# A two-block transformer layer on one core: experts on half-height slots in two column lanes, with row numbers found by products

## What was changed

- Each expert's rows are padded to slots of 64 rows, at most 96 slots. The slots, in the order of experts, are cut into six streams of 16 slots. Two lanes hold three streams each; a step takes one slot of each lane, so there are 48 steps of 2 x 64 rows.
- Each lane's products use one half of TensorE's columns (`tile_position`), with weights of its own; the two lanes' products alternate.
- Each stream has its own weight buffers. Its weights are loaded by indirect transfers from GpSimd, one row per partition; where the stream's expert is the one it already holds, the row number is out of bounds and nothing is moved.
- The routing stage goes away. The choice of experts is made in the front, block by block on VectorE (`choose`). Counts, places and the expert of each slot are found by small products; the token number of each row by 32 products of two one-hot matrices, accumulated in PSUM, with no scatter and no list in device memory.
- The normalised rows are stored with their columns permuted, so that an expert's weights are contiguous per partition (8 KB). Stores of the results go from SyncE.

```diff
-NT = 2 * NE
+SLOT, NS = 64, 96
...
-                    nc.scalar.activation(xn2, xb[:, b % 4, :], ACT.Copy, scale=sm[:, RSX, 0:1]).then_inc(xn2_ready, 1)
+                    nc.scalar.activation(xn2.rearrange("p (k q) -> p k q", k=KD), xb[:, b % 4, :].rearrange("p (q k) -> p k q", k=KD), ACT.Copy, scale=sm[:, RSX, 0:1]).then_inc(xn2_ready, 1)
...
+                def choose(b):
+
+                    from_last, groups_from_last = g.numbers[:, 0:NE], g.numbers[:, NE:NE + NG]
+                    masked, hit = pick[:, 0, :], pick[:, 1, :]
+                    v.drain()
+                    V.tensor_reduce(best[:, 0:1], g.logits[:, b, 0:NG], AX.X, ALU.max)
+                    v.drain()
+                    V.scalar_tensor_tensor(out=grp[:, 0, :], in0=g.logits[:, b, 0:NG], scalar=best[:, 0:1], in1=groups_from_last, op0=ALU.is_equal, op1=ALU.mult)
+                    v.drain()
+                    V.tensor_reduce(best[:, 1:2], grp[:, 0, :], AX.X, ALU.max)
+                    v.drain()
+                    V.tensor_scalar(grp[:, 1, :], groups_from_last, best[:, 1:2], None, ALU.is_equal)
+                    v.drain()
+                    V.tensor_scalar(grp[:, 0, :], grp[:, 1, :], -1.0, 1e30, ALU.add, ALU.mult)
+                    v.drain()
+                    V.tensor_tensor(masked.rearrange("p (a e) -> p a e", a=NG), g.logits[:, b, NG:].rearrange("p (a e) -> p a e", a=NG),
+                                    grp[:, 0, :].unsqueeze(2).to_broadcast([P, NG, EPG]), ALU.add)
+                    for n in range(2):
+                        v.drain()
+                        V.tensor_reduce(g.top[:, n, b:b + 1], masked, AX.X, ALU.max)
+                        v.drain()
+                        V.scalar_tensor_tensor(out=hit, in0=masked, scalar=g.top[:, n, b:b + 1], in1=from_last, op0=ALU.is_equal, op1=ALU.mult)
+                        v.drain()
+                        V.tensor_reduce(g.first[:, n, b:b + 1], hit, AX.X, ALU.max)
+                        v.drain()
+                        V.tensor_scalar(both[:] if n == 0 else hit, from_last, g.first[:, n, b:b + 1], None, ALU.is_equal)
+                        if n == 0:
+                            v.drain()
+                            V.scalar_tensor_tensor(out=masked, in0=both[:], scalar=-2e30, in1=masked, op0=ALU.mult, op1=ALU.add)
+                    v.drain()
+                    V.tensor_tensor(both[:], both[:], hit, ALU.add)
+                    v.drain()
+                    V.tensor_tensor(g.counts[:, b + 1, :], g.counts[:, b, :], both[:], ALU.add)
...
                         logits(t)
+                        choose(t)
                     if p is not None:
...
-def stage_route(nc, g):
...
-                pool.wait_ge(routed, 1)
-                for n in range(2):
-                    for b in range(NB):
-                        pool.indirect_dma_start(out=g.ids[:, :], out_offset=bass.IndirectOffsetOnAxis(ap=g.route[:, b, n:n + 1].bitcast(U32), axis=0),
-                                                in_=tok[:, b:b + 1], in_offset=None).then_inc(scattered, 16)
-                pool.wait_ge(scattered, 16 * 2 * NB)
...
+    LANES, PHASES = 2, 3
+    STREAMS = LANES * PHASES
+    TURNS = NS // STREAMS
+    STEPS = NS // LANES
+    RING = 3
+    SKIP = 2 * NE * P
+    PLACE, IN_ORDER, STREAM, TURN, LANE, ROW, STEP, OUT = range(8)
...
-        ids = sb("e_ids", [P, NT], U32)
-        tile_ids = sb("e_tile_ids", [P, RING], U32)
+        wgu = sb("e_gateup", [P, STREAMS, 2, KD, FF])
+        wd = sb("e_down", [P, STREAMS, 2, D])
...
-                def load(i, u, uses):
-                    e = sp.value_load(g.tile_expert[0:1, bass.ds(i, 1)], min_val=0, max_val=NE - 1)
-
-                    sp.wait_ge(s["w_free"], i + 1)
-                    for n, w in enumerate((g.w_exp_gate, g.w_exp_up)):
-                        sp.dma_start(wgu[:, u, :, n * FF:(n + 1) * FF], w[0, bass.ds(e, 1)].rearrange("o (k p) f -> p (o k) f", p=P)).then_inc(w_loaded[u], 16)
-                    sp.dma_start(wd[:, u, :, :], g.w_exp_down[0, bass.ds(e, 1)].rearrange("o (k p) n -> p (o k) n", p=P)).then_inc(w_loaded[u], 16)
-                rings(sp, load)
...
+                def load(w, into, t, lane, loaded):
+                    slot = stream(t, lane) * TURNS + t // PHASES
+                    pool.indirect_dma_start(out=into, out_offset=None, in_=w,
+                                            in_offset=bass.IndirectOffsetOnAxis(ap=load_at[:, slot:slot + 1], axis=0),
+                                            bounds_check=NE * P - 1, oob_is_err=False).then_inc(loaded[stream(t, lane)], 16)
+
+                def load_up(t):
+                    if t >= PHASES:
+                        pool.wait_ge(up_done, t - PHASES + 1)
+                        settle(g, pool)
+                    for lane in range(LANES):
+                        for n, w in enumerate((g.w_exp_gate, g.w_exp_up)):
+                            load(w[0].rearrange("e (p k) f -> (e p) (k f)", p=P), wgu[:, stream(t, lane), n, :, :].rearrange("p k f -> p (k f)"), t, lane, gu_loaded)
+
+                def load_down(t):
+                    if t >= PHASES:
+                        pool.wait_ge(down_done, 2 * (t - PHASES) + 2)
+                        settle(g, pool)
+                    for lane in range(LANES):
+                        load(g.w_exp_down[0].rearrange("e (p k) n -> (e p) (k n)", p=P), wd[:, stream(t, lane), :, :].rearrange("p k n -> p (k n)"), t, lane, d_loaded)
+
+                def gather(t):
+                    if t >= RING:
+                        pool.wait_ge(xT_done, t - RING + 1)
+                        settle(g, pool)
+                    pool.indirect_dma_start(out=xg[:, t % RING, :], out_offset=None, in_=g.xn2[:, :],
+                                            in_offset=bass.IndirectOffsetOnAxis(ap=ids[:, t:t + 1], axis=0)).then_inc(gathered[t % RING], 16)
+
+                pool.wait_ge(loads_ready, 1)
+                settle(g, pool)
+                load_up(0)
+                load_down(0)
+                pool.wait_ge(ids_ready, 1)
+                settle(g, pool)
+                gather(0)
+                load_up(1)
+                load_down(1)
+                gather(1)
+                load_up(2)
+                load_down(2)
+                gather(2)
+                for t in range(PHASES, STEPS):
+                    load_up(t)
+                    gather(t)
+                    load_down(t)
...
+                for n in range(2):
+                    pe.wait_ge(found, n + 1)
+                    for b in range(NB):
+                        mm = nc.tensor.matmul(px[:, 1, 0:STEPS], in_row[n][:, b, :], in_step[:, n, b, :], start=(n == 0 and b == 0), stop=(n == 1 and b == NB - 1))
+                mm.then_inc(ids_done, 1)
...
+                def up(t):
+                    for lane in range(LANES):
+                        pe.wait_ge(gu_loaded[stream(t, lane)], 32 * (t // PHASES + 1))
+                    pe.wait_ge(xT_read, t + 1)
+                    if t >= 2:
+                        pe.wait_ge(act_ready, t - 1)
+                    for k in range(KD):
+                        for lane in range(LANES):
+                            mm = nc.tensor.matmul(ph[lane_cols(lane), t % 2, :], xT[:, k, lane_cols(lane)], wgu[:, stream(t, lane), :, k, :],
+                                                  start=(k == 0), stop=(k == KD - 1), tile_position=(0, lane * SLOT))
+                    mm.then_inc(up_done, 1)
...
+                def down(t):
+                    for lane in range(LANES):
+                        pe.wait_ge(d_loaded[stream(t, lane)], 16 * (t // PHASES + 1))
+                    pe.wait_ge(aT_read, t + 1)
+                    for n in range(2):
+                        if t:
+                            pe.wait_ge(y_read, 2 * t - 1 + n)
                         for k in range(2):
-                            mm = nc.tensor.transpose(pa[:, k * P:(k + 1) * P], ac[:, k * P:(k + 1) * P], g.square[:, C_ID, :])
-                        mm.then_inc(s["aT_done"], 1)
-                    if f:
-                        i, u, uses = f
-                        pe.wait_ge(w_loaded[u], 48 * uses)
-                        pe.wait_ge(s["xT_read"], i + 2)
-                        for k in range(KD):
-                            mm = nc.tensor.matmul(ph[:, u % 2, :], xT[:, k, :], wgu[:, u, k, :], start=(k == 0), stop=(k == KD - 1))
-                        mm.then_inc(s["up_done"], 1)
-                        if not isinstance(i, int) or i < NT - 1:
-                            turn_rows(i + 1, (u + 1) % RING, uses + (u + 1) // RING)
+                            for lane in range(LANES):
+                                mm = nc.tensor.matmul(py[lane_cols(lane), n, :], aT[:, k, lane_cols(lane)], wd[:, stream(t, lane), k, n * 512:(n + 1) * 512],
+                                                      start=(k == 0), stop=(k == 1), tile_position=(0, lane * SLOT))
```

(183 more changed lines are left out.)

274 lines of the change are left out of this document (105 added, 169 removed).

## The program it belongs to

```python
def hierarchical_moe(h, w_rg, b_rg, w_re, b_re, w_gate, w_up, w_down):
    tok = h.reshape(-1, D)                                   # 2048 x 1024
    g_prob = softmax(tok @ w_rg + b_rg)                      # 4 groups
    g_w, g_idx = lax.top_k(g_prob, 1)
    e_logits = (tok @ w_re + b_re).reshape(N, N_GROUPS, EXPERTS_PER_GROUP)
    e_sel = e_logits[jnp.arange(N), g_idx[:, 0]]
    e_w, e_idx = lax.top_k(softmax(e_sel), TOP_K)            # two of 8
    e_w = e_w / jnp.sum(e_w, axis=-1, keepdims=True)
    weights = (g_w * e_w)
    expert = (g_idx * EXPERTS_PER_GROUP + e_idx).reshape(-1)
    order = jnp.argsort(expert)
    xs = tok[order // TOP_K]                                 # 4096 rows
    sizes = jnp.bincount(expert, length=N_EXPERTS)
    hg = lax.ragged_dot(xs, w_gate, sizes)                   # 1024 -> 256
    hu = lax.ragged_dot(xs, w_up, sizes)
    ys = lax.ragged_dot(jax.nn.silu(hg) * hu, w_down, sizes) # 256 -> 1024
    ys = ys[jnp.argsort(order)].reshape(N, TOP_K, D)
    return jnp.einsum('nkd,nk->nd', ys, weights)
```

## Baseline

| | |
|---|---|
| median of 3 runs | 5157.28 us (5152.38 to 5159.94) |
| profiled execution | 5163.88 us, span 5162.1 us |
| PE, PEld busy | 4540.5 us (88%), 2789.6 us (54%) |
| DVE, ACT, POOL busy | 2493.8, 1400.4, 528.6 us |
| DMA | 821.97 MB, 159 GB/s over the span |
| granted TensorE clock | 0.929 of full speed, mean |

### One profiled run, no edit

The page is one execution under the profiler, slowest core; times in us unless marked ns, Lnnn a source line. Parts: engine busy times, 40 slices in busy tenths (PEclk is TensorE's granted clock), DMA queues, the critical chain, the costliest instruction groups (busy, mean ns, idle before and its releaser), DMA issues. The chain is left out here.

```text
span 5162.1 us, 62484 instructions
## 1 busy us (share of the span) xinstructions
PE 4540.5 (88%) x21837; PEld 2789.6 (54%) x21837; DVE 2493.8 (48%) x5807; ACT 1400.4 (27%) x2899; POOL 528.6 (10%) x589
## 2 busy tenths in 40 slices
PE   7899998989844999996777999999975889998998
PEld 6555555555522444443443645454533667877775
DVE  5432333232341333332434999999974655542222
ACT  1222333323210111111223740110104667761000
POOL 0000000101012010001113200000011111100010
PEclk9899999999967999998888999999987989999999
DMA  9553545454406999993445434444454222222231
GB/s 319 186 167 127 176 137 174 135 171 140 134 18 227 369 369 367 367 363 138 141 133 164 113 97 129 133 114 113 116 168 143 79 77 77 59 96 84 90 102 57
DMA packets 802312, 821.97 MB, mean 159 GB/s; under 512 B 171960, under 2 KB 646288, under 8 KB 801440
## 3 DMA queue, kind: packets, MB, share of 16 engines
q1 hardware_dynamic: 700976, 647.50, 39.3%
q0 software_dynamic: 24848, 86.67, 4.8%
q10 hardware_dynamic: 76256, 84.76, 4.6%
HBM read 678.44 MB, written 143.53 MB: 159 GB/s over the span
## 5 line engine op out<-in xcount | busy, mean ns | idle before, releaser
L1782 PE MATMUL l_unit<-l_xT,l_w 128*128 128x512 f32 x2048 | 909.0, 593 | 29.3 <-DMA l_xT<-mid_xn3T 29.3
L1782 PEld LDWEIGHTS l_unit<-l_xT,l_w 128*128 128x128 f32 x2048 | 387.2, 190 | 465.6 <-issue 457.6
L1880 DVE TENSOR_SCALAR_CACHE_REDUCE l_work<-l_score,l_trial 128x384 bf16<-128x384 f32 (+1 forms) x434 | 617.3, 1476 | 8.9
L413 PE MATMUL f_ring<-f_win,f_hT 128*128 128x512 f32 x1024 | 483.5, 628 | 16.5 <-DVE f_state L930 9.7
L1361 PE MATMUL e_ph<-e_gateup,e_rowsT 128*128 128x512 f32 x1024 | 454.1, 597 | 4.9 <-DVE e_rowsT L1409 4.9
L413 PEld LDWEIGHTS f_ring<-f_win,f_hT 128*128 128x128 f32 x1024 | 200.4, 201 | 258.0 <-issue 242.9
L1361 PEld LDWEIGHTS e_ph<-e_gateup,e_rowsT 128*128 128x128 f32 x1024 | 191.0, 192 | 222.3 <-issue 220.0
L521 PE MATMUL f_ring<-f_wout,f_trio 128*128 128x512 f32 x512 | 257.1, 660 | 20.7 <-DVE f_trio L887 20.7
L1519 PE MATMUL b_pp<-b_w,b_xT 128*128 128x424 f32 (+1 forms) x512 | 233.8, 620 | 36.8 <-DVE b_xT L1593 36.8
L2230 DVE CUSTOM_DVE_ANT_0 sparse_scores<-sparse_s,sparse_pen 128x512 f32<-128x512 f32 (+3 forms) x320 | 182.9, 608 | 160.5 <-PE sparse_s L128 144.2
L2339 PE MATMUL o_branch<-o_y,w_branches 128*128 128x128 f32 x2048 | 233.3, 276 | 13.6 <-DMA o_gates<-mid_gzT 13.6
(11 more groups left out here) (361 smaller groups left out, 6759.7 us busy)
## 6 DMA issues: line engine op xcount, KB each, us to landing
f_win<-in_w_in SPq DMA_DIRECT2D x64, 2048.0 KB, 8.0
l_w<-in_w_in SPq DMA_DIRECT2D x144, 512.0 KB, 4.0
e_gateup<-in_w_exp_gate SPq DMA_DIRECT2D x64, 1024.0 KB, 8.7
e_gateup<-in_w_exp_up SPq DMA_DIRECT2D x64, 1024.0 KB, 10.9
e_down<-in_w_exp_down SPq DMA_DIRECT2D x64, 1024.0 KB, 13.3
f_win<-in_w_in SPq DMA_DIRECT2D x128, 256.0 KB, 4.1
mid_ys<-e_out ACTq DMA_DIRECT2D x64, 512.0 KB, 7.2
f_wout<-in_w_ada SPq DMA_DIRECT2D x24, 1024.0 KB, 10.1
```

What stands on the lines that cost most here:

```text
L413: mm = nc.tensor.matmul(to[:, :], hT[:, k, :], w[:, k, :], start=(k == 0), stop=(k == KD - 1))
L1782: mm = nc.tensor.matmul(pu[n % 2][:, :], w[:, n % WB, k, :], xT[:, t % 2, k, :], start=(k == 0), stop=(k == KD - 1))
L1880: V.tensor_scalar(unread, score(b), at_least(b), None, op, ALU.add, accum_out=count[:, b:b + 1])
```

## Expected

It took the expert stage as bound by TensorE, busy without a gap, with the DMA engines also full, and routing as leaving TensorE nearly idle. Sum: 65 + 182 - 47 = 200 us saved, 4957 us, range 4885 to 5065.

## Measured

Run time went down by 2.8%.

The changed kernel takes 5009.82 us (median, 5002.01 to 5014.5) against 5158.61 us: ratio 0.9715, 95% interval 0.9699 to 0.9730, 149 us faster. The profiled execution took 5008.31 us, its span is 5006.4 us, 155.7 us less than the span before.

What follows compares the result with a forecast made beforehand.

Steps and rivals of the forecast that it cites:

- Routing without scatter and read-back: Between last logits and first expert product: no scatter or read-back, 50 us in place of 115, 65 us saved.
- Choosing experts block by block on VectorE: In the front: per-block choosing costs about 4 us of VectorE, expected hidden behind the block's last projection.
- Sixteen fewer tiles: Expert stage: 48 steps for 64 tiles of 11.40 us save 182 us, provided both 64-column halves run at once.
- 10 us for changes between full width and column tiles: Expert stage, TensorE: 10 us given back for mode switches.
- 37 us for filling the streams and for rows that queue behind bunched loads: Expert stage: 7 us given back for filling six streams, 30 for row gathers queued behind bunched loads.
- Loading only at a new expert: Expert stage: 37 loads of 3.1 MB for 64, mean demand falling to about five sixths of the DMA rate.
- GpSimd at 9 us a step: Expert stage: GpSimd issues seven transfers a step, about 9 us at the scatters' price, just under the step.
- slower case: Expert stage: halves run in turn, products double, up to 500 us more, near 5450 us; any slowdown given 0.06.

## Review

### Why the prediction was right

The time, 5009.8 us, lies in the forecast range of 4885 to 5065 and on the forecast side, 53 us above the forecast 4957. All the larger misses among its terms fall on one side, so none hid another: the range had room for them. The main cause of the measured gain is the one forecast: two 64-row slots on TensorE's column halves cost nearly what one 128-row tile did, 12.06 us against 11.40, so 48 steps replace 64 tiles, and the expert stage from first to last product fell from 736.6 to 629.3 us, by 107.3. With the two lanes' products issued one lane after the other, and nothing else changed, the kernel took 5208.8 us, slower than before the change. The second cause is the shorter routing, 66.1 us.

Step by step, in the profiled executions:

- **Routing without scatter and read-back, forecast 65 us: held.** From the last logits to the first expert product it takes 49.2 us in place of 115.3, 66.1 less. Thirty-two scatters of 1.3 us and the read-back are gone; two groups of 16 products, 7 us a group, take their place.
- **Choosing experts block by block on VectorE, forecast at 4 us a block and hidden behind TensorE's projections: 4.7 us, and held for all blocks but the last two.** Through the blocks before those, both kernels stand at the same time to 0.04 us (a row at 1439.68 and 1439.72). The last block's choosing lies bare within the 49.2 us of routing. That of the block before it stands ahead of copies that TensorE needs, and TensorE waits 4.16 us for them where it waited 1.38; the last logits come at 1502.9 us in place of 1497.5. Five more profiles with the same front have the last logits at 1501 to 1512 us, so of the 5.4 us only the 2.8 of longer wait are shown to be the choosing's.
- **Sixteen fewer tiles, 182 us, if the halves run at once: held**, because the two lanes' products stand close together in TensorE's order. The trace of the kernel before had shown four 32-column tiles at once on short products; the same held for two 64-column tiles on products of 512 columns.
- **10 us for changes between full width and column tiles: mis-sized, three times too small.** The four changes in a step make it 0.66 us longer than a tile, 32 us over 48 steps. With four more changes (two extra transposes a step, set among the lanes' products and not among full-width work) the step grew by another 0.65 us. The Trainium skill, "TensorEngine Tiling (Array Packing)", Key Properties, says that changing the tiling mode drains TensorE. The trace fits that, with 0.16 us a change here; it shows the price and not the drain itself.
- **37 us for filling the streams and for rows that queue behind bunched loads: 43 us measured.** The stage is 50.4 us longer than 48 undisturbed steps; the tiles of before lost 7 in the same way. The mechanism was the one forecast in the main: 26.7 us of TensorE's waits in the stage were for rows while the DMA engines were 66% busy, so the rows came late without any lack of mean DMA rate. Issuing each step's gather ahead of its weights cut the stage to 598.8 us and the kernel to 4972.1. That edit also issues the gather 5.2 us sooner, so how much of the delay was the queue and how much the late issue stays open.
- **Loading only at a new expert, forecast 37 loads: 35, and needed.** With all 96 slots loaded the kernel took 5216.4 us, the DMA engines full at 421 GB/s.
- **GpSimd at 9 us a step, priced by the scatters: held**, 0.95 us for the gather of 4 KB rows and 0.99 for each of the six loads of 8 KB rows, with 0.30 between two. TensorE's waits name no GpSimd work; what the place of the gather among the seven issues cost is the open point above.

The rest of the shortfall, 12.7 us, lies behind the expert stage, in code that the change leaves alone: from the first projection of the combine stage to the end 2785.5 us against 2772.8 before. Five more kernels with the same instructions from there on took 2770.3 to 2781.4, so this stretch varies by some 11 us without a change, and the 12.7 us are put down to that; no run shows it for certain. The sum: 66.1 - 5.4 + 107.3 - 12.7 = 155.3 of the 155.7 us between the two spans.

The forecast's slower case, halves one after the other at near 5450 us, was mis-sized too. With the lanes in turn the step was 17.31 us and the kernel took 5208.8, since the down products still overlapped in full and gate and up over four records.

### What to carry to other kernels

Two half-height problems can share TensorE's column halves at nearly the price of one, if their products alternate in the instruction order. Count the changes between column tiles and full-width work; putting full-width work together where the dependencies allow it should save some of them, which no run here tried. On one queue, issue what is needed first and is small (the rows) ahead of what is large and can wait (the weights). A rate read from one kind of load (368 GB/s) is not that of another (421), so take it from loads of the same kind.

### What the runs showed of the hardware

- A change between full width and two column tiles cost TensorE 0.16 us, with 512-column float32 products in the tiles and, in part, 128-column transposes at full width.
- Column tiles overlapped in full when their products alternated or took turns in twos (3.59 and 3.64 us for the down products), and mostly not when they took turns in eights (12.22 us for 7.02): there twelve records ran singly, four in pairs with four of the other lane, twelve singly. The Trainium skill, "TensorE: Matmul & The Clock Gate", Part 3, has products start strictly in the order in which they are issued. This trace differs: with eight of one lane issued ahead of eight of the other, the second lane's first record ran beside the first lane's thirteenth of sixteen. How far the reach goes with products of other lengths no run here tells.
- Full DMA engines moved 368 GB/s with SyncE's loads of expert weights, whose runs were 1 KB and 4 KB, and 421 GB/s with GpSimd's loads of 8 KB a partition. The runs differ in queue and run length together, so which of the two it was stays open.
